# Mixture-of-experts stage: experts in 64-row blocks, two blocks side by side in the array, with unsplit float32 weights, and row transfers only for places that hold a token

### Which function is being tuned?

```python
def hierarchical_moe(h, w_rg, b_rg, w_re, b_re, w_gate_e, w_up_e, w_down_e):
    ...
    g_sel = jnp.argmax(g_logits, axis=-1)
    ...
    top_val, top_idx = lax.top_k(e_in_group, TOP_K_IN_GROUP)      # 2 of 8
    weights = p_group * jax.nn.softmax(top_val, axis=-1)
    expert_id = g_sel[:, None] * EXPERTS_PER_GROUP + top_idx
    combine = jnp.sum(jax.nn.one_hot(expert_id, N_EXPERTS, dtype=jnp.float32) * weights[..., None], axis=1)
    ...
    for e in range(N_EXPERTS):                                    # 32
        he = jax.nn.silu(ht @ w_gate_e[e]) * (ht @ w_up_e[e])     # 1024 -> 256
        y = y + combine[:, e:e + 1] * (he @ w_down_e[e])          # 256 -> 1024
```

### Which lines change?

A block holds 64 places instead of 128. There are 32 + 16 = 48 blocks, computed as 24 pairs: the two blocks of a pair take the two halves of the 128 places. Their matmuls alternate, each with a 128x64 stationary operand, and write the lower and the upper 64 partitions of the same bank. Rows and weights stay plain float32: the splits of expert weights, rows and `he` are gone, and one float32 matmul stands where three float32r matmuls stood. The weights are read straight from the landing buffers, of which there are 16 instead of 6 (laid over buffers of the layer before). A place without a token has an index beyond the bounds check, so its row is neither gathered nor stored. y is scattered by GpSimd to row choice*512 + token, so that the last stage reads it with plain transfers instead of gathers. Spare blocks without an owner load no weights, as before. The diff, cut:

```diff
 N_EXPERTS = N_GROUPS * PER_GROUP
 D_EXPERT = 256
 CHUNK = 64
-SPARE = 2 * S // P - 1
+CAP = 64
+SPARE = 2 * S // CAP
 BLOCKS = N_EXPERTS + SPARE
+PAIRS = BLOCKS // 2
 WIDE, ROWS_AHEAD = 4, 3
+NO_ROW = 1 << 16
 LEVELS = 6
...
+         "pick": p[:, None] + P * np.arange(8)[None, :] - float(NO_ROW),
+         "place": np.broadcast_to(np.arange(CAP), (P, CAP)), "block_id": np.broadcast_to(np.arange(BLOCKS), (P, BLOCKS)),
...
+    second_half.close()
     with ExitStack() as ph:
+        e_over_ring = sb(ph, "e_over_ring", [P, 4 + RAW + 2 * SLOTS, UNIT])
...
-        e_h_hi, e_h_lo = sb(ph, "e_h_hi", [P, 2, KT, P], F32R), sb(ph, "e_h_lo", [P, 2, KT, P], F32R)
+        e_h_turned = sb(ph, "e_h_turned", [P, 2, KT, P])
...
-    RAWS = RAW + WIDE
+    RAWS = WIDE + RAW + 2 * SLOTS + 4
...
     e_order = []
-    for e in range(N_EXPERTS):
-        e_order.append(e)
-        if e % 4 == 3 and e > 3:
-            e_order.append(N_EXPERTS + e // 4 - 1)
+    for j in range(SPARE // 2):
+        e_order += [2 * j, 2 * j + 1, N_EXPERTS // 2 + j]
     e_units = []
-    for k in range(BLOCKS + 1):
-        if k < BLOCKS:
-            e_units += [(e_order[k], 0), (e_order[k], 1)]
+    for k in range(PAIRS + 1):
+        if k < PAIRS:
+            e_units += [(2 * e_order[k] + s, half) for half in range(2) for s in range(2)]
         if k >= 1:
-            e_units += [(e_order[k - 1], 2)]
-    e_raws = [z[:, :] for z in ring2["raw"]] + [e_wide[:, i, :] for i in range(WIDE)]
+            e_units += [(2 * e_order[k - 1] + s, 2) for s in range(2)]
+    last_slots = [(n_units - 1 - i) % SLOTS for i in range(SLOTS)]
+    e_raws = [e_wide[:, i, :] for i in range(WIDE)] + [e_over_ring[:, 4 + i, :] for i in range(RAW)]
+    e_raws += [e_over_ring[:, 4 + RAW + part * SLOTS + i, :] for i in reversed(last_slots) for part in range(2)]
+    e_raws += [e_over_ring[:, i, :] for i in range(4)]
...
+    def gate_at(k, half):
+
+        first = 4 + 6 * (k - 1) if k else 0
+        return first + 2 * half, first + 2 * half + 1
 
     def down_at(k):
-        return 3 * k + 4 if k + 1 < BLOCKS else 3 * k + 2
-
...
-    def sp_use(Y, m):
-        for n in loads_at(m):
-            if e_units[n][0] < N_EXPERTS:
-                Y.wait_ge(*e_lo.at(n - RAWS))
+    def sp_use(Y, ms):
+        for m in ms:
+            n = m + RAWS
+            if n < len(e_units) and e_units[n][0] < N_EXPERTS:
+                Y.wait_ge(*unit_read(m))
                 sp_load_expert(Y, n)
...
+        Y.wait_ge(*pe_mix.at("mix_x", KT - 1))
...
         Y.wait_ge(*w_lo.at(router_unit))
-        for m in range(RAWS):
+        for m in range(WIDE + RAW + 2 * (SLOTS - 1)):
             sp_load_expert(Y, m)
+        Y.wait_ge(*pe_e.at("router"))
+        for m in range(WIDE + RAW + 2 * (SLOTS - 1), RAWS):
+            if e_units[m][0] < N_EXPERTS:
+                sp_load_expert(Y, m)
         Y.wait_ge(*act_e.at("row", KT - 1, 3))
         for t in range(4):
             Y.dma_start(h_rows[t * P:(t + 1) * P, :], row_of(t, slice(0, D))).then_inc(*h_store.mark(t))
-        y_rows_at = y_rows.rearrange("(p b) d -> p b d", b=BLOCKS)
-        for k in range(BLOCKS + 1):
-            if k < BLOCKS:
-                for m in gate_at(k):
-                    sp_use(Y, m)
+        for k in range(PAIRS + 1):
+            if k < PAIRS:
+                for half in range(2):
+                    sp_use(Y, gate_at(k, half))
             if k >= 1:
                 sp_use(Y, down_at(k - 1))
-                Y.wait_ge(*act_e.at("y", k - 1))
-                Y.wait_ge(*dve_e.at("y", k - 1))
-                Y.dma_start(y_rows_at[:, e_order[k - 1], :], e_y_row[:, (k - 1) % 2, :]).then_inc(
-                    *y_store[(k - 1) % 2].mark(k - 1))
+        for k in (PAIRS - 2, PAIRS - 1):
+            Y.wait_ge(*y_store[k % 2].at(k))
+        for t in range(4):
+            for c in range(2):
+                row = c * S + t * P
+                Y.dma_start(e_raws[t][:, c * D:(c + 1) * D], y_rows[row:row + P, :]).then_inc(*gather_dma[t].mark(c))
         for t in range(4):
             Y.wait_ge(*dve_e.at("out", t, 1))
             Y.dma_start(out[t * P:(t + 1) * P, :], e_y_row[:, t % 2, :]).then_inc(*out_store[t % 2].mark(t))
...
+    side_rows = [slice(CAP * s, CAP * (s + 1)) for s in range(2)]
...
     def pe_gate_up(T, k):
-        i = k % 2
         b = take_bank(T, ("e_gate", k), dve_e, "he", k)
-        for half, m in enumerate(gate_at(k)):
-            T.wait_ge(*e_lo.at(m))
-            T.wait_ge(*dve_e.at("h_lo", k, half))
-            hi, lo = [z[:, :].rearrange("p (k c) -> p k c", k=4) for z in (e_hi_of(m), e_lo_of(m))]
+        for half in range(2):
+            ms = gate_at(k, half)
+            for m in ms:
+                T.wait_ge(*raw_landed(m))
+            T.wait_ge(*(act_e, dve_e)[half].at("h_turned", k, half))
             for c in range(4):
                 kt = 4 * half + c
-                matmul(T, b[:, :], e_h_hi[:, i, kt, :], hi[:, c, :], kt == 0, False)
-                matmul(T, b[:, :], e_h_hi[:, i, kt, :], lo[:, c, :], False, False)
-                mm = matmul(T, b[:, :], e_h_lo[:, i, kt, :], hi[:, c, :], False, kt == KT - 1)
+                for m, rows in zip(ms, side_rows):
+                    mm = matmul(T, b[rows, :], e_h_turned[:, k % 2, kt, rows],
+                                e_raws[m % RAWS].rearrange("p (k c) -> p k c", k=4)[:, c, :], kt == 0, kt == KT - 1)
             mm.then_inc(*pe_e.mark("gate", k, half))
 
     def pe_turn_he(T, k):
-        b = take_bank(T, ("turn_he", k), dve_e, "he_lo", k)
+        b = take_bank(T, ("turn_he", k), act_e, "he_turned", k)
         T.wait_ge(*dve_e.at("he", k))
         for c in range(2):
             mm = T.transpose(b[:, c * P:(c + 1) * P], e_he[:, k % 2, c * P:(c + 1) * P], const("ident"))
         mm.then_inc(*pe_e.mark("turn_he", k))
 
     def pe_down(T, k):
-        i, m = k % 2, down_at(k)
-        T.wait_ge(*e_lo.at(m))
-        T.wait_ge(*dve_e.at("he_lo", k))
-        hi, lo = [z[:, :].rearrange("p (k c) -> p k c", k=2) for z in (e_hi_of(m), e_lo_of(m))]
+        ms = down_at(k)
+        for m in ms:
+            T.wait_ge(*raw_landed(m))
+        T.wait_ge(*act_e.at("he_turned", k))
         for half in range(2):
             b = take_bank(T, ("down", k, half), (act_e, dve_e)[half], "y", k)
             cols = slice(half * S, (half + 1) * S)
             for c in range(2):
-                matmul(T, b[:, :], e_he_hi[:, i, c, :], hi[:, c, cols], c == 0, False)
-                matmul(T, b[:, :], e_he_hi[:, i, c, :], lo[:, c, cols], False, False)
-                mm = matmul(T, b[:, :], e_he_lo[:, i, c, :], hi[:, c, cols], False, c == 1)
+                for m, rows in zip(ms, side_rows):
+                    mm = matmul(T, b[rows, :], e_he_turned[:, k % 2, c, rows],
+                                e_raws[m % RAWS].rearrange("p (k c) -> p k c", k=2)[:, c, cols], c == 0, c == 1)
             mm.then_inc(*pe_e.mark("down", k, half))
...
-        for k in range(BLOCKS + 1):
-            if k < BLOCKS:
+        for k in range(PAIRS + 1):
+            if k < PAIRS:
                 pe_gate_up(T, k)
-            if k + 1 < BLOCKS:
+            if k + 1 < PAIRS:
                 pe_turn_rows(T, k + 1)
             if k >= 1:
                 pe_down(T, k - 1)
-            if k < BLOCKS:
+            if k < PAIRS:
                 pe_turn_he(T, k)
...
-    def act_use(A, m):
-        for n in unit_splits(m):
-            A.wait_ge(*raw_landed(n))
-            if n >= SLOTS:
-                A.wait_ge(*unit_read(n - SLOTS))
-            else:
-                done, event = unit_end[n_units + n - SLOTS]
-                A.wait_ge(*done.at(*event))
-            A.activation(e_hi_of(n)[:, :], e_raws[n % RAWS], ACT.Copy).then_inc(*e_hi.mark(n))
...
-        for c in range(2):
-            half = r_of_block[:, 4 * c:4 * c + 4, :]
-            V.tensor_tensor(half, half, econst("token").unsqueeze(2).to_broadcast([P, 4, BLOCKS]), ALU.mult).then_inc(
-                *dve_e.mark("of_block") if c else dve_e.mark("of_block_0"))
-        stt(V, r_slot_f, r_rank_of, float(BLOCKS), r_block_of, ALU.mult, ALU.add).then_inc(*dve_e.mark("slot_f"))
-        V.wait_ge(*dve_e.now())
-        V.tensor_copy(e_slot, r_slot_f).then_inc(*dve_e.mark("slot"))
-        owners = r_over[0][:, 0:SPARE * 32].rearrange("p (b e) -> p b e", b=SPARE)
+        V.tensor_tensor(r_of_block, r_of_block, econst("pick").unsqueeze(2).to_broadcast([P, 8, BLOCKS]),
+                        ALU.mult).then_inc(*dve_e.mark("of_block"))
...
-    def dve_use(V, m):
-        for n in unit_splits(m):
-            V.wait_ge(*e_hi.at(n))
-            V.tensor_tensor(e_lo_of(n)[:, :], e_raws[n % RAWS], e_hi_of(n)[:, :].bitcast(F32), ALU.subtract).then_inc(
-                *e_lo.mark(n))
+        ts(V, r_picked, held("table")[:, 0:PAIRS], float(NO_ROW), None, ALU.add).then_inc(*dve_e.mark("picked"))
+        V.wait_ge(*dve_e.now())
```

(188 more changed lines are left out.)

9 lines of the change are left out of this document (removed).

### What did one profiled run look like?

One profiled execution on the slowest core, in us unless ns is written; L12 is line 12 of the kernel. 1 busy time (PEld: TensorE's weight loads), 2 busy tenths in 40 slices (PEclk: granted clock), 3 DMA queues, 4 the chain that ended last, 5 costly groups with the idle time before them and its releaser, 6 DMA issues. The chain is left out here.

```text
span 2835.4 us, 43384 instructions
## 1 busy us (share of the span) xinstructions
PE 2639.3 (93%) x18366; PEld 2156.6 (76%) x18366; DVE 1815.0 (64%) x2228; ACT 1260.4 (44%) x1683; POOL 226.2 (8%) x161
## 2 busy tenths in 40 slices
PE   8989999999999999999999999968887888799996
PEld 6767878888888778788888787756666666688885
DVE  6765455454579864554545667446657465799996
ACT  4454343232356642332323433344433334688884
POOL 1001010000000010100000200011011001132321
PEclk9999999999999999999999999979999989899998
DMA  4223322222221132232323352320210333899995
GB/s 167 80 89 108 104 83 95 96 97 95 98 75 60 60 104 90 74 104 89 104 89 104 106 202 95 140 69 14 39 23 19 100 123 132 320 384 377 376 379 215
DMA packets 94720, 367.37 MB, mean 130 GB/s; under 512 B 31808, under 2 KB 37056, under 8 KB 60736
## 3 DMA queue, kind: packets, MB, share of 16 engines
q1 hardware_dynamic: 84736, 339.94, 34.1%
q0 software_dynamic: 9792, 24.66, 2.6%
HBM read 347.77 MB, written 38.80 MB: 136 GB/s over the span
## 5 line engine op out<-in xcount | busy, mean ns | idle before, releaser
L552 PE MATMUL bank<-xg_hi,w_hi 128*128 128x512 f32 x1504 | 596.7, 397 | 12.0 <-DVE xg_lo L574 12.0
L552 PE MATMUL bank<-xg_lo,w_hi 128*128 128x512 f32 x1504 | 586.1, 390 | 0.0
L552 PE MATMUL bank<-xg_hi,w_lo 128*128 128x512 f32 x1504 | 586.1, 390 | 0.0
L539 DVE TENSOR_TENSOR w_lo<-w_raw,w_hi 128x2048 fp32r<-128x2048 f32 x165 | 378.7, 2296 | 194.5 <-ACT w_hi L535 194.4
L535 ACT ACTIVATE w_hi<-w_raw 128x2048 fp32r<-128x2048 f32 x165 | 314.3, 1906 | 229.4 <-PE bank L552 206.3
L552 PEld LDWEIGHTS bank<-xg_hi,w_hi 128*128 128x128 f32 x1504 | 282.7, 188 | 77.3 <-DVE w_lo L539 11.9
L552 PEld LDWEIGHTS bank<-xg_lo,w_hi 128*128 128x128 f32 x1504 | 282.8, 188 | 63.8 <-issue 5.8
L552 PEld LDWEIGHTS bank<-xg_hi,w_lo 128*128 128x128 f32 x1504 | 282.7, 188 | 59.2
L3213 DVE TENSOR_TENSOR w_lo<-e_w_raw,w_hi 128x2048 fp32r<-128x2048 f32 x77 | 174.5, 2285 | 10.1 <-ACT w_hi L3018 10.1
L3018 ACT ACTIVATE w_hi<-e_w_raw 128x2048 fp32r<-128x2048 f32 x77 | 147.7, 1918 | 28.8 <-PE bank L552 28.8
L552 PE MATMUL bank<-f_h_hi,w_hi 128*128 128x512 f32 x384 | 151.3, 394 | 0.0
(11 more groups left out here) (498 smaller groups left out, 5256.2 us busy)
## 6 DMA issues: line engine op xcount, KB each, us to landing
w_raw<-stream SPq DMA_DIRECT2D x165, 1024.0 KB, 4.9
e_w_raw<-expert_rows SPq DMA_DIRECT2D x63, 1024.0 KB, 9.1
w_raw<-expert_rows SPq DMA_DIRECT2D x33, 1024.0 KB, 8.3
y_rows<-e_y_row SPq DMA_DIRECT2D x39, 512.0 KB, 8.5
p_spill<-p_stage SPq DMA_DIRECT2D x36, 256.0 KB, 2.2
na_bias<-bias_na SPq DMA_DIRECT2D x32, 160.0 KB, 5.1
mix_gate<-p_spill SPq DMA_DIRECT2D x16, 256.0 KB, 2.8
rw_rkv<-p_spill SPq DMA_DIRECT2D x12, 256.0 KB, 4.5
```

The costliest lines, as they stand in the source:

```text
L539: V.tensor_tensor(ring(m)["lo"][m % SLOTS][:, :], ring(m)["raw"][m % RAW][:, :], ring(m)["hi"][m % SLOTS][:, :].bitcast(F32), ALU.subtract ...
L552: return T.matmul(out_ap, lhsT, rhs, start=first, stop=last, skip_group_check=True)
```

### How fast was the old version?

| | |
|---|---|
| measured time, median of 3 | 2838.11 us |
| span of the profiled execution | 2835.4 us |
| first loads of expert weights issued | 2396.1 us |
| first transpose of gathered rows | 2425.2 us |
| one split of a 128x2048 weight unit | 1918 ns ScalarE, 2285 ns VectorE, 117 units |
| rows of one block, VectorE | `e_h_lo` 680 ns twice, `e_y_row` 684 ns, `e_he` 413 ns, `e_he_lo` 414 ns |
| HBM read, written | 347.77 MB, 38.80 MB |
| software_dynamic queue (all gathers) | 24.66 MB |
| start of the last 12 down matmuls | 2802.37 us, for 3.04 us |

### What was predicted before the run?

DMA was taken to bound the expert stage: 124 MB at 392 GB/s, about 316 us from 2396, ending near 2712. Last pairs (12 us) and tail give a span near 2750; 3 us plus queue gaps make 2758 us, range 2730 to 2798.

### What happened to the run time?

The edit saved 2.9% of the run time.

The changed kernel takes 2752.93 us (median of 4 runs, 2751.35 to 2755.99) against 2837.27 us before (median of 4, the three launches given above and one more); the ratio is 0.9705, with a 95% interval of 0.9691 to 0.9718. The profiled execution's span is 2750.1 us, 85.3 us less than the 2835.4 of before.

A forecast was written before the change was run, and what follows sets the result against it.

The forecast's parts named there:

- the overlap: Expert-stage 128x64 matmuls alternating between partition halves run two at once: 256 columns cost 0.122 us against 0.227 at full width.
- VectorE and ScalarE have room: In the expert stage, removing the splits leaves each of these engines about 2 us a pair, so neither bounds it.
- the price of a float32 matmul: On TensorE in the expert stage, a plain float32 matmul of 512 columns costs 0.455 us, making a pair 6.8 us.
- what sets the end: In the expert stage DMA sets the end: 124 MB at 392 GB/s, about 316 us, loads ending near 2712 us.
- four spare blocks in use: Among the expert weight loads, a guessed four spare blocks serve experts with over 64 tokens, 3.1 MB each.
- The tail behind the last down matmul: From the last down matmul to the kernel's end: 30 us before, some 5 us less with plain loads.
- The slower clock: TensorE's clock may sag in the expert stage: 24 pairs take 326 us at half clock, 163 at full.

### Why the time came out where the prediction had it, and where its reasoning failed

**What caused the gain.** TensorE paced the stage before and after. Before, 39 blocks took 9.47 us each, 369 us; after, 24 pairs take 12.0 us each, 288 us. That is 81 of the 85 us. In the 360 us from 2440 to 2800 of the kernel before, TensorE waited for VectorE and ScalarE 1.3 us in all. A pair costs more than a block, but 24 pairs stand in place of 39 blocks. The gain rests on the two blocks of a pair running at the same time on the two halves of the array's columns: with both sides written to the same 64 partitions, and nothing else changed, the kernel took 2996.8 us instead of 2752.9, and an instruction 0.434 us instead of 0.219. Without the overlap the change would have lost 160 us. No run keeps the split operands in the new blocks, so how much of the gain the plain float32 operands carry stays open.

**Right: the overlap.** The prediction took it from the attention's matmuls with 128x64 operands, which cost half of those with 128x128 operands (0.122 against 0.227 us for 256 columns). The run with both sides on the same 64 partitions confirms it. The Trainium skill, in "TensorE: Matmul & The Clock Gate", Part 3, says that the start partition of the output sets the column position of a matmul's tile, and that matmuls on different tiles of the array run concurrently. The trace agrees: 0.219 us an instruction side by side, 0.434 us on the same side.

**Right: VectorE and ScalarE have room.** The prediction gave each about 2 us a pair. They were busy 48.2 and 41.9 of 50 us before, and 6.4 and 6.9 of 40 us after, which is 1.9 and 2.1 us a pair. But VectorE, nearly full as it was, did not set the pace before either (the 1.3 us above).

**Failed: the price of a float32 matmul.** The prediction divided a group's busy time by its count, got 0.455 us, and multiplied by the 12 matmuls of one side in the program, the other 12 running beside them; with 10 transposes that made 6.8 us a pair and 163 us for 24 pairs. But that count is of instructions, and a plain float32 matmul is two of them: the attention's product of `xa_pT` and `xa_v` is issued 32 times (2 layers, 4 heads, 2 x 2 tiles) and stands 64 times in the trace. Sized rightly from the same rows, a pair is 24 x 0.455 + 10 x 0.132 = 12.2 us, and 12.0 was measured. The missed factor made TensorE 131 us too short over the 24 pairs (163 instead of 294 us), and so the sum ended with the wrong engine.

**Failed, as a result: what sets the end.** The prediction gave the end to DMA; TensorE sets it. With only half the columns of most expert weights loaded, the stage moved 210 instead of 386 GB/s and the kernel took 2752.8 us, the same. With the rows of all empty places gathered and stored again, 16.8 MB more, it took 2755.3 us, which the intervals do not tell apart, so skipping those rows is no visible part of the gain either. And with the store of the h rows put ahead of part of the first weight loads, the same bytes in another order, it took 2746.4 us, 6.5 less, as the first transpose came 6.4 us earlier. DMA is close behind, though: with the 8 pairs of spare blocks left out TensorE had 96 us less to do, but the kernel took 2709.8 us, 43 us less. Its first transpose came 9.4 us later, as four more weight loads stood ahead of the h rows, and for the rest TensorE waited for weight loads, which ran at 423 GB/s.

**Failed: four spare blocks in use.** The prediction guessed that four would hold tokens and load 3.1 MB of weights each. None did: the software queue moved 8.44 MB, which is the 1024 rows in and out. The guess made the forecast end of DMA later (2712 us; the last load landed by 2695) and hid the first error: the forecast put the last matmul at 2712 + 12 = 2724 us, and the one measured ended at 2722.6 us for another reason. That the forecast of 2758 us is only 5 us off is luck. Without the four blocks its own sum would have been 12.6 MB / 392 GB/s = 32 us shorter, 2726 us, below its range.

**Not foreseen: a later start.** 12 MB of weights now stand in the queues ahead of the h rows instead of 6, so the rows land 8 us later (2427.9 against 2419.7 us) and the first transpose comes 7.4 us later (2432.6 against 2425.2 us). The run that stored them ahead of part of the weight loads won 6.5 us of that back. The tail behind the last down matmul was forecast 5 us shorter and became 2.5 us shorter, 27.5 instead of 30.0.

**The slower clock did not come.** The prediction allowed for a clock that sags with idle TensorE. TensorE was never idle between 2440 and 2700 us and the granted clock was 1.00 there; in the 15 us before that it was busy 7.4 us and the clock 0.64. In the run without spare pairs it was busy 31.3 of 40 us in one window, and the clock was 0.91.

### What carries over to other kernels?

Before multiplying a group's time per instruction by the matmuls in the source, divide the group's count by the number of times that the source issues it: here a plain float32 matmul counts twice, and this factor decided which engine bounds the stage. Two engines that both look fully busy need not both be the bound; take bytes away from one of them, or give it bytes, and see whether the time moves. And when transfers are requested far ahead, look at which small store, needed soon, now stands behind them.

### What did the runs show of the hardware?

- Matmuls of different column halves need not alternate one by one in the program. With each group's matmuls of one side issued before those of the other, groups of 4 instructions a side lost almost nothing (3.63 us for 16, against 3.58 alternating), and groups of 8 lost 1.9 us (8.90 us for 32, against 7.02). The trace shows matmuls starting ahead of ones issued earlier on the other side. The Trainium skill, in "TensorE: Matmul & The Clock Gate", Part 3, has matmuls start strictly in program order. With 0.434 us an instruction on one side, and no matmul starting before those issued ahead of it, the four groups of 4 would take 13 x 0.434 = 5.6 us. The measurement, 3.63 us, decides.
- A DMA share of 0.98 was not the limit: the changed kernel moved 386 GB/s at that share, with the rows of all empty places transferred too it moved 417 GB/s at 1.02 in the same time, and without the spare pairs 423 GB/s at 1.01.
- The profile page's line on HBM reads is no measure of what moved: it has 368.20 MB with the empty places skipped and 368.21 MB with all of them gathered. It seems to count the skipped rows as if they were read. The software queue's line tells the two apart, 8.44 against 25.20 MB, and that difference is the 16.8 MB of rows.
